# Both halves of a pair's scatter moved between the next pair's gate and up products, in a two-layer trunk with a mixture of experts

## The chip, the cores and the metric

One core of one Trainium2 chip runs the whole kernel. The metric is the device time of one execution in microseconds (us), from the first to the last instruction; the time before is the median of three executions.

## The reference

256 tokens (128 of a prompt, 128 of a sample) of width 1024 pass two layers. The first layer mixes tokens by differential attention and spatial gating, the second by centred pooling. Each layer ends with a mixture of 16 experts, of which every token uses two, all in float32:

```python
gates = jnp.sum(jax.nn.one_hot(e_idx, N_EXPERTS, dtype=jnp.float32) * wts[..., None], axis=1)
g = jnp.einsum('td,edf->tef', t, w_gate)          # 1024 -> 512 for each expert
u = jnp.einsum('td,edf->tef', t, w_up)
a = jax.nn.silu(g) * u * gates[:, :, None].astype(t.dtype)
return jnp.einsum('tef,efd->td', a, w_down).reshape(B, S, D)
...
x = x + g2 * moe(h, router_w, router_b, w_gate[l], w_up[l], w_down[l])
```

## The kernel before

The 16 experts of a layer are worked as 8 pairs, each expert with 64 token slots, so that a pair fills 128 rows. The tokens of a pair are gathered by an indirect DMA and transposed on TensorE (PE); then come the gate, up and down products, and last a scatter, which multiplies the pair's output by a map of gates and adds it into four PSUM banks (0 to 3) that hold the layer's sum for all tokens. The scatter has two halves, one for each group of 128 tokens. It is not done in the pair's own turn but in the next pair's, between that pair's up and down products, and for the last pair behind its down product. Weights come through a ring of 9 slots of 2 MB; a pair has 6 such units (two each of gate, up and down), and a slot is loaded again once the product that read it is done. PE waits for a pair's gate, up and down units separately.

Of the kernel before, what the change touches and what calls it, by code (L numbers as in the profile page):

```python
# [135 lines left out]
def trunk_kernel(nc, x_prompt, x_sample, cache_k, cache_v, c, c_ctx, norm1_g, norm2_g, w_ada, b_ada,  # L136
# [5 lines left out]
    with ExitStack() as ctx:  # L142
# [3 lines left out]
        def sem(name):  # L146
            return ctx.enter_context(nc.semaphore(name))
# [31 lines left out]
        bank = [ctx.enter_context(nc.psum_tensor(f"bank{i}", [P, 512], F32)) for i in range(8)]  # L179
# [92 lines left out]
        gate_done, up_done, silu_done, act_ready = sem("gate_done"), sem("up_done"), sem("silu_done"), sem("act_ready")  # L272
        actT_psum, actT_ready, ST_ready = sem("actT_psum"), sem("actT_ready"), sem("ST_ready")
        down_half = sem("down_half")
        down_done, y_act, y_dve, scat_done = sem("down_done"), sem("y_act"), sem("y_dve"), sem("scat_done")
# [202 lines left out]
        def _(eng):  # L478
# [117 lines left out]
            def gathered_transposes(p):  # L596
                eng.wait_ge(xs_in[p % 2], 16 * (p // 2 + 1))
                src = xs[p % 2]
                for k in range(KD):
                    last = nc.tensor.transpose(bank[6 + k // 4][:, (k % 4) * P:(k % 4 + 1) * P], src[:, k::KD], ident)  # L600
                last.then_inc(xgT_psum, 1)
# [9 lines left out]
            def four_tiles(out, lhs, slots, of, width, nk, first=0):  # L611


                a, b = (SLOT * i for i in slots)
                tiles = ((ring[:, bass.ds(of * (b - a) + a, SLOT)], 0, 32), (ring[:, b:b + SLOT], 32, 64),
                         (ring[:, a:a + SLOT], 64, 96), (ring[:, a:a + SLOT], 96, 128))
                for k in range(nk):
                    for w, c0, c1 in tiles:
                        last = mm(out[c0:c1, :], lhs[:, k, c0:c1], w[:, width * k + first:width * k + first + 512],  # L619
                                  start=k == 0, stop=k == nk - 1, skip_group_check=True)  # L620
                return last

            def project(out, slots, of):
                return four_tiles(out, xg, slots, of, FF, KD)

            def down(slots, of, q):
                return four_tiles(bank[6 + q], actT, slots, of, D, KF, 512 * q)

            def activation_transposes():
                for k in range(KF):  # L630
                    last = nc.tensor.transpose(bank[4][:, k * P:(k + 1) * P], act[:, k::KF], ident)
                return last

            def scatter(n, s):
                for q in range(2):
                    last = mm(bank[2 * s + q][:, :], STg[n % 2][:, s, :], ysb[:, q, :], start=False, stop=False,  # L636
                              skip_group_check=True)
                return last
# [48 lines left out]
            def pair(l, p):  # L687

                start, filled, _ = LAYER[l]
                ln = NPAIR * l  # L690
                slots, landed = [], []
                for j in range(PAIR_UNITS):
                    n = PAIR_UNITS * p + j
                    i = (start + n) % NSLOT
                    slots.append(i)
                    landed.append(16 * (filled[i] + 1 + sum((start + m) % NSLOT == i for m in range(n))))

                def wait_unit(*js):
                    for j in js:
                        eng.wait_ge(w_landed[slots[j]], landed[j])  # L700

                n = ln + p
                eng.wait_ge(xg_act, n + 1)
                eng.wait_ge(xg_dve, n + 1)
                if p == 0:
                    eng.wait_ge(routed, l + 1)
                of = eng.value_load(of_b[0:1, p:p + 1], min_val=0, max_val=1)
                wait_unit(0, 1)
                project(bank[4], slots[0:2], of).then_inc(gate_done, 1)
                wait_unit(2, 3)  # L710
                project(bank[5], slots[2:4], of).then_inc(up_done, 1)
                if p:
                    eng.wait_ge(y_act, n)
                    eng.wait_ge(y_dve, n)
                if p + 1 < NPAIR:
                    gathered_transposes(n + 1)
                if p:
                    eng.wait_ge(ST_ready, n)
                    scatter(n - 1, 0)
                eng.wait_ge(act_ready, n + 1)  # L720
                activation_transposes().then_inc(actT_psum, 1)
                if p:
                    scatter(n - 1, 1).then_inc(scat_done, 1)
                wait_unit(4, 5)
                eng.wait_ge(actT_ready, n + 1)
                eng.wait_ge(xg_act, ln + min(p + 2, NPAIR))
                down(slots[4:6], of, 0).then_inc(down_half, 1)
                eng.wait_ge(xg_dve, ln + min(p + 2, NPAIR))
                down(slots[4:6], of, 1).then_inc(down_done, 1)
                if p == NPAIR - 1:  # L730
                    eng.wait_ge(ST_ready, n + 1)
                    eng.wait_ge(y_act, n + 1)
                    eng.wait_ge(y_dve, n + 1)
                    scatter(n, 0)
                    scatter(n, 1).then_inc(scat_done, 1)
# [7 lines left out]
            def moe(l):  # L743
                eng.wait_ge(counted, l + 1)
                overflow(eng, ovf_pe, OVF_PE, l, overflow_tile(l), before=lambda: before(l))
                if l == 0:
                    eng.wait_ge(mod_ready, 5)
                gathered_transposes(NPAIR * l)
                for p in range(NPAIR):
                    pair(l, p)  # L750
# [712 lines left out]
```

## Time and profile before

| what | before |
|---|---|
| time, median of 3 runs | 790.14 us (786.01 to 790.98) |
| the profiled execution's own time | 785.47 us |
| its span | 783.6 us |
| PE busy | 651.8 us (83%) |
| weight loads of PE (PEld) busy | 245.0 us (31%) |
| VectorE (DVE) busy | 189.7 us (24%) |
| ScalarE (ACT) busy | 101.1 us (13%) |
| mean DMA rate over the span | 365 GB/s |
| gate, up and down units, 32 DMA issues each | 2048.0 KB each |
| chain that ended last, by engine | PE 58%; DMA 25%; DVE 12% |
| chain, line of the three products of a pair (L619) | 31% |
| chain, DMA of up weights | 16% |
| chain, line of the scatter (L636) | 5% |

The chain that ended last is followed back from the last instruction to whatever released each step, so a share in it is time that set the end at that place; busy time alone does not say that. In the 40 slices of the page the DMA engines are 90% busy or more in nearly all slices, and less at the start, between the two layers and at the end. The products of the pairs (L619), the scatter (L636), the transposes of the gathered rows (L600) and of the activation (L631) are all PE work.

### The profile page before, as it was taken

The numbers are of one execution on the slowest core, as the hardware profiler recorded it, in microseconds if no ns is written. First come the engines' busy times: TensorE is split into PE (matmuls) and PEld (weight loads), VectorE is DVE, ScalarE is ACT, GpSimd is POOL, SyncE is SP. The second block draws the span as 40 slices with busy tenths as digits, with TensorE's granted clock in tenths as the row PEclk, the third lists the DMA queues.
The fourth block names the chain that finished last, engine by engine and source line by source line (L and its number), as shares of the span: only waits on it lengthen the run. The fifth ranks groups of instructions, "written<-read, shape, count | busy, mean of one in ns | idle before, by whom it ended". The sixth has DMA issues, their size and how long they took to land.

```text
span 783.6 us, 10551 instructions
## 1 busy us (share of the span) xinstructions
PE 651.8 (83%) x4444; PEld 245.0 (31%) x4447; DVE 189.7 (24%) x509; ACT 101.1 (13%) x202; POOL 18.9 (2%) x26
## 2 busy tenths in 40 slices
PE   3499999798749999889898988343999999888985
PEld 0054445333223333223233224122333332332321
DVE  0457106327630101000010027664000100100103
ACT  0110106212020000000000012211001000000001
POOL 0000000000000000000000000001000000000000
PEclk9689999999859999999999999655999999999998
DMA  8989435979999999999999999962699999999961
GB/s 341 372 317 392 187 125 195 423 305 417 432 401 426 426 426 427 427 427 425 430 427 427 424 416 421 424 283 68 244 422 427 425 424 428 427 427 427 428 258 54
DMA packets 35802, 286.00 MB, mean 365 GB/s; under 512 B 4100, under 2 KB 5892, under 8 KB 17316
## 3 DMA queue, kind: packets, MB, share of 16 engines
q1 hardware_dynamic: 32132, 272.12, 83.5%
q0 software_dynamic: 3040, 11.01, 3.7%
q10 hardware_dynamic: 576, 2.10, 0.7%
q8 instruction: 40, 0.66, 0.3%
q14 instruction: 14, 0.11, 0.0%
HBM read 281.55 MB, written 3.67 MB: 364 GB/s over the span
## 4 chain that ended last, share of the span: by engine, by line
PE 58%; DMA 25%; DVE 12%; issue 3%; ACT 1%; SPq 0%; DVEq 0%; ACTq 0%
PE bank L619 31%; DMA ring<-in_w_up_dram 16%; PE bank L769 9%; PE bank L636 5%; DMA ring<-in_w_gate_dram 4%; DMA ring<-in_w_ada_dram 4%; PE bank L843 3%; PE bank L491 2%; PE bank L600 2%; DVE h L1134 1%; DVE x L1152 1%; DVE work L1146 1%; PE bank L535 1%; DVE h L1120 1%; DVE hT L1266 1%
## 5 line engine op out<-in xcount | busy, mean ns | idle before, releaser
L619 PE MATMUL bank<-ring,work 128*32 128x512 f32 (+1 forms) x3072 | 352.4, 616 | 32.4 <-DMA ring<-in_w_up_dram 20.5
L619 PEld LDWEIGHTS bank<-ring,work 128*32 128x32 f32 x3072 | 100.5, 113 | 279.8 <-issue 279.8
L1317 DVE TENSOR_TENSOR work<-work,bank 128x512 f32<-128x512 f32 x16 | 11.0, 688 | 258.6 <-PE bank L619 258.6
L769 PE MATMUL bank<-ring,hT 128*128 128x512 f32 x160 | 71.0, 606 | 0.8 <-ACT hT L937 0.8
L491 PE MATMUL bank<-ring,condT 128*32 128x512 f32 x384 | 53.2, 696 | 21.3 <-DMA ring<-in_w_ada_dram 20.7
L636 PE MATMUL bank<-hT,work 128*128 128x512 f32 x128 | 60.2, 596 | 1.8 <-DVE hT L1321 1.8
L907 ACT ACTIVATE work<-bank 128x512 f32<-128x512 f32 x53 | 31.0, 597 | 234.4 <-PE bank L600 136.9
L1321 DVE COPY hT<-bank 128x512 f32<-128x512 f32 x16 | 11.1, 692 | 159.7 <-PE bank L619 159.7
L769 PEld LDWEIGHTS bank<-ring,hT 128*128 128x128 f32 x160 | 31.0, 195 | 39.7 <-issue 39.7
L971 ACT ACTIVATE work<-bank 128x512 f32<-128x512 f32 x16 | 9.6, 597 | 162.2 <-PE bank L619 162.2
L636 PEld LDWEIGHTS bank<-hT,work 128*128 128x128 f32 x128 | 22.2, 192 | 21.5 <-issue 21.5
L843 PE MATMUL bank<-ring,hT 128*128 128x512 f32 x64 | 28.7, 599 | 0.0
L491 PEld LDWEIGHTS bank<-ring,condT 128*32 128x32 f32 x384 | 12.2, 120 | 51.0 <-issue 35.9
L506 PE MATMUL bank<-modp,sel_b 32*128 32x512 bf16 x48 | 10.4, 457 | 20.4 <-DVE work L1146 8.7
L591 PE MATMUL bank<-pick,hT 128*128 128x4 bf16 (+1 forms) x64 | 5.8, 191 | 19.2 <-issue 15.5
L535 PE MATMUL bank<-tab,h 128*128 128x128 f32 x64 | 12.4, 353 | 9.6 <-DVE h L1137 9.6
L1146 DVE TENSOR_TENSOR work<-bank,work 128x512 f32<-128x512 f32 x16 | 11.1, 691 | 37.1 <-ACT work L907 36.7
L907 ACT ACTIVATE hT<-bank 128x512 f32<-128x512 f32 x16 | 9.6, 597 | 74.3 <-PE bank L619 74.3
L843 PEld LDWEIGHTS bank<-ring,hT 128*128 128x128 f32 x64 | 11.8, 190 | 14.5 <-issue 14.5
L937 ACT ACTIVATE hT<-bank 128x512 f32<-128x512 f32 x16 | 9.2, 595 | 44.6 <-PE bank L535 44.3
L535 PEld LDWEIGHTS bank<-tab,h 128*128 128x128 f32 x64 | 10.3, 206 | 14.6 <-DVE h L1137 11.9
L1017 ACT ACTIVATE ring<-bank 128x512 f32<-128x512 f32 x10 | 6.0, 598 | 55.7 <-PE bank L769 55.7
(184 smaller groups left out, 358.9 us busy)
## 6 DMA issues: line engine op xcount, KB each, us to landing
ring<-in_w_gate_dram SPq DMA_DIRECT2D x32, 2048.0 KB, 29.6
ring<-in_w_up_dram SPq DMA_DIRECT2D x32, 2048.0 KB, 31.1
ring<-in_w_down_dram SPq DMA_DIRECT2D x32, 2048.0 KB, 30.3
ring<-in_w_ada_dram SPq DMA_DIRECT2D x24, 2048.0 KB, 17.2
ring<-in_w_in_dram SPq DMA_DIRECT2D x5, 2048.0 KB, 20.7
ring<-in_w_out_dram SPq DMA_DIRECT2D x2, 2048.0 KB, 9.6
h_rows<-h POOLq DMA_DIRECT2D x4, 512.0 KB, 9.8
gam<-in_norm_g_dram ACTq DMA_DIRECT2D x3, 512.0 KB, 10.2
```

The costliest lines, as they stand in the source:

```text
L491: mm(bank[ADA_BANK[b]][32 * g:32 * g + 32, :], condT[:, k, :], w[:, g, :], start=k == 0, stop=False, skip_group_check=True)
L506: return mm(out, sel_b[32 * g:32 * g + 32, s * P:(s + 1) * P], modp[32 * g:32 * g + 32, (3 * l + u // 4) % 4, :], start=True, stop=True)
L535: last = nc.tensor.transpose(bank[4 + j][:, kk * P:(kk + 1) * P], h[:, s, 4 * j + kk::KD], ident)
L600: last = nc.tensor.transpose(bank[6 + k // 4][:, (k % 4) * P:(k % 4 + 1) * P], src[:, k::KD], ident)
L619: last = mm(out[c0:c1, :], lhs[:, k, c0:c1], w[:, width * k + first:width * k + first + 512], start=k == 0, stop=k == nk - 1, skip_group_c ...
L636: last = mm(bank[2 * s + q][:, :], STg[n % 2][:, s, :], ysb[:, q, :], start=False, stop=False, skip_group_check=True)
L769: last = mm(bank[i % 2][:, :], hT[:, k, s * P:(s + 1) * P], w[:, k, :], start=k == 0, stop=k == KD - 1)
L843: last = mm(bank[ri][:, :], hT[:, k, s * P:(s + 1) * P], w[:, k, :], start=k == 0, stop=k == KD - 1)
L907: return eng.activation(dst, b[:, cols], ACT.Copy)
L1146: ins = eng.tensor_tensor(tmp, bank[ri % 4][:, :], gate[:, ri % 2, :], ALU.mult)
L1317: eng.tensor_tensor(act, act, bank[5][:, :], ALU.mult).then_inc(act_ready, 1)
L1321: eng.tensor_copy(ysb[:, 1, :], bank[7][:, :]).then_inc(y_dve, 1)
```

## The change

In every pair but a layer's first, the scatter of the pair before, both halves together, moves from behind the up product to between the gate and the up product. Its three waits (for the two copies of the pair's output, and for the scatter map) move with it. The gathered transposes of the next pair and the activation transposes then follow the up product with no scatter between them or behind them. The last pair's own scatter stays where it was.

```diff
                 wait_unit(0, 1)
                 project(bank[4], slots[0:2], of).then_inc(gate_done, 1)
-                wait_unit(2, 3)
-                project(bank[5], slots[2:4], of).then_inc(up_done, 1)
                 if p:
                     eng.wait_ge(y_act, n)
                     eng.wait_ge(y_dve, n)
+                    eng.wait_ge(ST_ready, n)
+                    scatter(n - 1, 0)
+                    scatter(n - 1, 1).then_inc(scat_done, 1)
+                wait_unit(2, 3)
+                project(bank[5], slots[2:4], of).then_inc(up_done, 1)
                 if p + 1 < NPAIR:
                     gathered_transposes(n + 1)
-                if p:
-                    eng.wait_ge(ST_ready, n)
-                    scatter(n - 1, 0)
                 eng.wait_ge(act_ready, n + 1)
                 activation_transposes().then_inc(actT_psum, 1)
-                if p:
-                    scatter(n - 1, 1).then_inc(scat_done, 1)
                 wait_unit(4, 5)
```

## Rows read from the trace of the kernel before

**Rows 1.** Windows: stretch, length, each engine's busy time (instructions), PEclk, DMA share, GB/s.
```profile
613.00:757.00 144.00, 133.03 (x1047) 44.40 (x1049) 11.27 (x19) 11.95 (x20) 2.81 (x3) 0.96 1.00 423
```

**Rows 2.** Chain of waits, second layer, first two pairs: start, length, what.
```profile
562.91 1.10 PE bank L600 x8
...
565.63 20.81 PE bank L619 x192
...
587.53 1.72 PE bank L636 x4
...
591.44 20.74 PE bank L619 x192
```

**Rows 3.** Timeline, last pair of each layer: start, length, instructions, [idle before, releaser].
```profile
443.09 7.07 PE L619 MATMUL bank<-ring,work 128*32 x64 [1.74 <-DMA ring<-in_w_up_dram]
...
749.37 8.66 PE L619 MATMUL bank<-ring,work 128*32 x64 [2.71 <-DMA ring<-in_w_up_dram]
...
762.07 7.07 PE L619 MATMUL bank<-ring,work 128*32 x64
```

## The prediction

> The experts' stage is bound by the weight stream: the DMA engines are fully busy at 423 GB/s [rows 1], so a pair's six units of 2048 KB take about 29.7 us, while PE needs 25.81 us for a pair when nothing makes it wait (565.63 to 591.44) [rows 2].
>
> The change removes no work. Up to now the scatter (two halves of 1.72 us) fills the wait for the activation: up ends at 586.44 and down starts at 591.44 [rows 2]. The first pair has no scatter, and shows the new order behind up: 2.72 us from up's end (562.91) to down (565.63) [rows 2]. A full pair then costs PE 3.44 + 2.72 instead of 5.00 us, about 1.2 us more, so 27.0 us, which still hides under 29.7 us of weights. The up slots come free 3.4 us later, which the queued loads should cover.
>
> What counts is the last pair, where PE waits for the up weights. In the second layer it stands idle 2.71 us, and up then takes 8.66 instead of 7.07 us [rows 3]. The scatter fills that idle time: gate ends at 746.66, scatter at 750.1, up at 757.2, and down starts 2.3 to 2.7 us later, at about 759.7 instead of 762.07, a gain of 2.4 us [rows 3]. In the first layer the idle time is 1.74 us, so up starts 1.7 us later than 443.09, and what is saved behind up pays for that: nothing gained [rows 3]. The sum is 2.4 us out of 790.14.
>
> The strongest way to the other side is that PE and not DMA sets the pace, through slots that come free too late: then 14 pairs lose 1.2 us each, and the time is about 807 us.
>
> I predict 787.7 us, with a range of 783.5 to 791.5 us. The chances are 0.07 for faster by over 1%, 0.88 for within 1%, and 0.05 for slower by over 1%.

## The result, and the profile after

The change made the kernel faster by a third of a per cent.

| what | before | after |
|---|---|---|
| time, median (22 runs of each, on the same chips) | 787.24 us (784.98 to 791.68) | 785.39 us (781.9 to 787.84) |
| ratio of after to before, 95% interval | 1 | 0.9964 (0.995 to 0.9978) |
| the profiled execution's own time | 785.47 us | 783.23 us |
| its span | 783.6 us | 781.4 us |
| chain that ended last, by engine | PE 58%; DMA 25% | PE 61%; DMA 20% |
| chain, line of the scatter (L636) | 5% | 6% |

The ratio is worth 2.8 us of 787.24 (1.7 to 3.9); the two profiled spans differ by 2.2 us.

The stretch of [rows 1] in the windows of the kernel after (stretch, length, busy time of PE, PEld, DVE, ACT and POOL, granted PE clock, DMA share, GB/s):

```profile
613.00:757.00 144.00, 135.81 (x1104) 50.54 (x1092) 11.96 (x20) 11.66 (x20) 2.81 (x3) 1.00 1.00 423
```

The weight stream runs as it did, at 423 GB/s with the DMA engines fully busy. PE is busy 135.8 instead of 133.0 us of the 144, and its granted clock is 1.00 instead of 0.96.

The chain of waits of the kernel after, second layer, first pairs, which answers to [rows 2] (start, length, what):

```profile
562.83 1.10 PE bank L600 x8
563.96 1.16 ACT work L905 x2
565.55 13.94 PE bank L619 x128
579.49 3.63 PE bank L636 x8
583.12 7.00 PE bank L619 x64
590.12 1.10 PE bank L600 x8
591.25 1.15 ACT work L905 x2
592.75 13.94 PE bank L619 x128
```

A pair that waits for no weights now reads down and next gate (13.94 us), scatter (3.63 us), up (7.00 us), and then a pause in which PE has only transposes and ScalarE's two copies stand in the chain: 2.63 us from 590.12 to 592.75. One pair takes 592.75 - 565.55 = 27.20 us, where it took 25.81 us.

The last pair of each layer in the timeline of the kernel after, which answers to [rows 3] (start, length, instructions, idle time before and its releaser):

```profile
433.15 7.07 PE L619 MATMUL bank<-ring,work 128*32 x64 [0.73 <-DMA ring<-in_w_gate_dram]
...
443.79 7.07 PE L619 MATMUL bank<-ring,work 128*32 x64
...
453.57 7.07 PE L619 MATMUL bank<-ring,work 128*32 x64 [1.07 <-ACT work L905]
...
739.54 7.07 PE L619 MATMUL bank<-ring,work 128*32 x64 [1.96 <-DMA ring<-in_w_gate_dram]
746.54 3.70 PE L636 MATMUL bank<-hT,work 128*128 128x512 f32 x8
750.17 7.07 PE L619 MATMUL bank<-ring,work 128*32 x64
...
758.13 0.75 PE L631 MATMUL bank<-tab,work 128*128 128x128 f32 x4 [0.88 <-DVE work L1315]
759.87 7.07 PE L619 MATMUL bank<-ring,work 128*32 x64 [0.99 <-ACT work L905]
```

In the same timeline of the kernel before, down of the first layer's last pair and gate of the second layer's:

```profile
454.19 7.07 PE L619 MATMUL bank<-ring,work 128*32 x64
...
739.59 7.07 PE L619 MATMUL bank<-ring,work 128*32 x64 [0.50 <-DMA ring<-in_w_gate_dram]
```

In the second layer gate starts at 739.54 us, when its weights have landed; it started at 739.59 before. The scatter stands where PE was idle, up no longer waits for its weights, and down starts at 759.87 instead of 762.07 us. These 2.20 us are the whole difference of the two spans.

In the first layer down starts at 453.57 instead of 454.19, which is 0.62 us earlier. In these two executions that lead is lost on the way to the second layer's experts, where the first pair's up product ends at 562.83 us, and ended at 562.91 before. The lead still stands when the second layer's pooling products start (484.21 instead of 484.84 us). The windows of these products, kernel before and then kernel after:

```profile
484.80:493.80 9.00, 8.96 (x50) 7.86 (x50) 1.82 (x3) 1.20 (x2) 0.00 (x0) 1.00 1.00 423
484.20:494.80 10.60, 10.59 (x50) 9.17 (x50) 1.79 (x3) 1.20 (x2) 0.00 (x0) 0.84 1.01 425
```

They took 8.96 us at a granted clock of 1.00 before and 10.63 us at 0.84 after. The first pair's gate and up products then made up 0.88 us of that, with 15.24 instead of 16.12 us.

What happens to PE's clock around the up product of the second layer's last pair is seen in the windows. The kernel before, PE's wait and the first part of up:

```profile
746.70:749.30 2.60, 0.00 (x0) 0.00 (x0) 0.00 (x0) 0.60 (x1) 0.00 (x0) 0.98 1.01 429
749.40:752.70 3.30, 3.30 (x16) 0.78 (x20) 0.00 (x0) 0.00 (x0) 0.00 (x0) 0.51 1.04 442
```

The kernel after, scatter and the first part of up:

```profile
746.60:750.20 3.60, 3.60 (x14) 1.41 (x13) 0.00 (x0) 0.60 (x1) 0.00 (x0) 1.00 1.02 432
750.20:753.40 3.20, 3.20 (x33) 1.04 (x36) 0.00 (x0) 0.00 (x0) 0.00 (x0) 1.00 0.99 420
```

Before, up began at half the clock (0.51, its level of 1.2 GHz) and got 16 matmuls done in 3.3 us; after, it runs at the full clock (1.00, 2.4 GHz), with 33 in 3.2 us.

### The profile page after: what moved, and what is told of

Its sections match the earlier page's. It is cut to its first block, busy times and chain, and to the rows that moved or that the text cites. A ratio compares the mean times of both kernels' runs of the same rounds, so it can differ in the third digit from the quotient of the medians.

```text
span 781.4 us, 10553 instructions
## 1 busy us (share of the span) xinstructions
PE 650.7 (83%) x4446; PEld 251.8 (32%) x4447; DVE 189.8 (24%) x509; ACT 100.2 (13%) x202; POOL 18.9 (2%) x26
## 4 chain that ended last, share of the span: by engine, by line
PE 61%; DMA 20%; DVE 12%; issue 4%; ACT 3%; SPq 0%; DVEq 0%; ACTq 0%
PE bank L619 33%; DMA ring<-in_w_gate_dram 12%; PE bank L767 9%; PE bank L636 6%; DMA ring<-in_w_ada_dram 4%; DMA ring<-in_w_down_dram 4%; PE bank L841 3%; PE bank L491 3%; ACT work L905 2%; PE bank L600 2%; DVE h L1132 1%; DVE x L1150 1%; DVE work L1144 1%; DVE h L1118 1%; PE bank L535 1%
## 5 line engine op out<-in xcount | busy, mean ns | idle before, releaser
L619 PE MATMUL bank<-ring,work 128*32 128x512 f32 (+1 forms) x3072 | 345.4, 604 | 30.6 <-ACT work L905 15.3
L619 PEld LDWEIGHTS bank<-ring,work 128*32 128x32 f32 x3072 | 103.1, 111 | 258.3 <-issue 258.2
L636 PE MATMUL bank<-hT,work 128*128 128x512 f32 x128 | 59.1, 605 | 1.8 <-DVE hT L1319 1.8
L636 PEld LDWEIGHTS bank<-hT,work 128*128 128x128 f32 x128 | 23.0, 189 | 38.3 <-issue 38.3
```

## The experiments

Theory: the gain lies in the last pair of the second layer alone, where the scatter fills PE's wait for the up weights; the cost of the new order in the other pairs is hidden under the weight stream. Rivals: the gain is spread over all pairs; or the new order is better for PE by itself.

### The new order in the last pair alone

```diff
+early = p == NPAIR - 1          # scatter between gate and up
+if early:
+    ...
 wait_unit(2, 3)
 project(bank[5], slots[2:4], of).then_inc(up_done, 1)
-if p:
+if p and not early:
```

> The new order in the last pair of each layer alone, the old one in pairs 1 to 6. Theory (the whole gain lies in the last pair of the second layer, where the scatter fills PE's wait for the up weights): the gate units of that pair land at about 739.5 us whatever the order, down starts at about 759.9 instead of 762.1, and the time is 0.9975 of the kernel before, as good as the full change (0.9964). Rival (the gain is spread over the pairs, since PE's clock no longer falls in their waits: granted clock 0.96 before and 1.00 after between 613 and 757 us): one pair in seven of the gain, a ratio of 0.9995.

Measured: ratio 0.9978 (0.9961 to 0.9996). The last pair of the second layer, in its timeline:

```profile
742.34 7.07 PE L619 MATMUL bank<-ring,work 128*32 x64 [0.50 <-DMA ring<-in_w_gate_dram]
749.35 3.70 PE L636 MATMUL bank<-hT,work 128*128 128x512 f32 x8
752.98 7.07 PE L619 MATMUL bank<-ring,work 128*32 x64
...
762.67 8.75 PE L619 MATMUL bank<-ring,work 128*32 x64 [0.99 <-ACT work L914]
```

The weights landed 2.8 us later in this execution, so absolute times do not compare; the distance from gate's start to down's start does: 20.33 us, the same as with the full change (739.54 to 759.87), where it was 22.48 us before (739.59 to 762.07). Behind it down took 8.75 instead of 7.07 us, so in this execution 1.68 of the 2.15 us were lost again. In the first layer the last pair gained nothing: down started at 454.36 us, and at 454.19 before. One pair of seven brings 0.22 of the 0.36%, and the intervals overlap. The 0.9995 of a gain spread over the pairs lies just inside the interval, so this time does not reject it; the next kernel does.

### The new order in all other pairs

```diff
+early = 0 < p < NPAIR - 1
```

> The new order in pairs 1 to 6 of each layer, the old one in the last pair. Theory (only the last pair counts): the last gate still starts at about 739.5 us, PE then stands idle some 2.7 us ahead of up, down starts at about 762, and the ratio to the kernel before is 1.000, give or take 0.001. Rival (gain spread over the pairs): 0.997.

Measured: ratio 0.9994 (0.9973 to 1.0016). In its timeline of the last pair of the second layer:

```profile
740.75 7.07 PE L619 MATMUL bank<-ring,work 128*32 x64 [1.95 <-DMA ring<-in_w_gate_dram]
750.53 8.59 PE L619 MATMUL bank<-ring,work 128*32 x64 [2.71 <-DMA ring<-in_w_up_dram]
...
763.16 7.08 PE L619 MATMUL bank<-ring,work 128*32 x64
```

Idle time, slow up product and distance (22.41 us from gate to down) are those of before. Six pairs of seven in the new order bring nothing that can be measured: the interval takes in 1, and leaves out the full change's 0.9964 and, narrowly, the 0.997 of a gain spread over the pairs. Both kernels change both layers, so the times do not part the first layer from the second; that rests on the traces.

### Both orders with half of each weight unit loaded

The same edit in the kernel before and in the changed one:

```diff
-eng.dma_start(slot(i), expert_weights(w, l, p + NPAIR * (j % 2), k)).then_inc(w_landed[i], 16)
+eng.dma_start(slot(i, SLOT // 2),
+              expert_weights(w, l, p + NPAIR * (j % 2), k)[:, 0:SLOT // 2]).then_inc(w_landed[i], 16)
```

> The kernel before, with only the first half of each of the experts' weight units loaded (1 MB instead of 2 MB, the rest of the slot keeps what it held), so that the weight stream needs about 15 us for a pair. Theory: PE never waits for weights in the pairs, a pair takes 25.8 us, and the experts' stages are set by PE alone. To be compared with the new order under the same halved loads.

> The changed kernel, with only the first half of each of the experts' weight units loaded. Theory (each pair costs PE 1.4 us more in the new order, 27.2 instead of 25.8 us, and only the weight stream at about 29.7 us a pair hides it): 6 pairs lose 1.4 us each and the last pair 2.2 us, so about 21 us over both layers more than the old order under the same halved loads. Rival (the new order is better for PE by itself, by its clock or by fewer stalls): equal or faster than the old order with halved loads.

Measured: 746.84 us in the old order and 768.36 us in the new one, one run of each, so the new order is 21.5 us slower (spans 745.0 and 766.5 us), where the 22 runs of the kernel before lie within 6.7 us of each other. The old order's timeline, second layer, where PE waits for nothing:

```profile
570.01 20.81 PE L619 MATMUL bank<-ring,work 128*32 x192
...
595.75 20.81 PE L619 MATMUL bank<-ring,work 128*32 x192
```

The new order's:

```profile
579.81 13.94 PE L619 MATMUL bank<-ring,work 128*32 x128 [0.99 <-ACT work L905]
...
607.01 13.94 PE L619 MATMUL bank<-ring,work 128*32 x128 [0.99 <-ACT work L905]
```

A pair takes 25.74 us in the old order and 27.20 us in the new one. The cost is real, and it shows as soon as the weights come fast enough. The rival of an order that is better for PE falls.

### The old order, with PE kept busy ahead of the last up product

```diff
 project(bank[4], slots[0:2], of).then_inc(gate_done, 1)
+if l and p == NPAIR - 1:
+    for i in range(12):
+        mm(bank[i % 4][:, :], zero_b[:, 0:P], zero_b[:, :], start=False, stop=False,
+           skip_group_check=True)
```

> The kernel before with its old order throughout; only the last pair of the second layer has 12 small products of zeros (bf16, 512 columns, about 0.22 us each) between its gate and its up product, added into banks 0 to 3, so that PE works through the 2.7 us in which it waited for the up weights. Theory (1.6 of the 2.2 us that the change gains there is the up product at full clock, the rest is the scatter moved out from behind it): granted clock 1.00 instead of 0.51 at up's start, up takes 7.1 instead of 8.66 us, down starts about 20.9 us behind gate instead of 22.5, and the ratio to the kernel before is 0.998. Rival (up is slow because its weights or their landing hold it up, not by its clock): up still takes 8.7 us, down starts 22.5 us behind gate, ratio 1.000.

Measured: ratio 0.9985 (0.9964 to 1.0006). The interval takes in 1, so the time decides nothing. Its timeline, second layer, last pair, from the down product of the pair before, which runs on into gate, to its own down product (one of the 12 small records is missing):

```profile
735.66 13.94 PE L619 MATMUL bank<-ring,work 128*32 x128
749.76 2.54 PE L712 MATMUL bank<-zero_b 128*128 128x512 bf16 x11 [0.16 <-issue]
752.23 7.08 PE L619 MATMUL bank<-ring,work 128*32 x64
...
763.34 7.07 PE L619 MATMUL bank<-ring,work 128*32 x64
```

The window of the zeros and of up's start:

```profile
749.00:753.00 4.00, 3.84 (x27) 1.38 (x24) 0.00 (x0) 0.60 (x1) 0.00 (x0) 1.00 0.99 414
```

Up begins at a granted clock of 1.00 and takes 7.08 us. From gate's end to down's start it is 13.74 us (749.60 to 763.34), where it was 15.41 before (746.66 to 762.07) and is 13.26 with the change (746.61 to 759.87). But the wait that the zeros filled was not the 2.71 us of before. In this execution gate followed the down product ahead of it without a gap, 1.23 us after its weights had landed (741.30 us in the trace), and the up weights landed at 751.09 us, 1.49 us after gate's end; without the zeros PE would have waited about 1.7 us, an estimate from up's start 0.23 us behind the landing in the kernel before. Waits of 1.73 and 1.74 us, in the first layers of this kernel and of the kernel before, left up at 7.07 us without any zeros. So it is not shown that zeros keep the clock up.

That the clock and not the landing made up slow is shown by the kernel with the new order in all other pairs. In each layer of it up of the last pair started 0.23 us behind the landing of its weights; it took 7.07 us at a granted clock of 1.00 in the first layer, and 8.59 us at 0.54 in the second (the windows stand in the last section).

## Why the prediction was right

The main cause of the measured outcome, 0.36% less time (ratio 0.9964, interval 0.995 to 0.9978), is the last pair of a layer, and in the profiled executions that of the second layer. Its gate product starts with the landing of its weights in either order (739.54 and 739.59 us), and its down product starts 20.33 instead of 22.48 us after gate's start. Of these 2.15 us 1.59 are PE's clock, which no longer falls to half ahead of the up product, and 0.56 the moved work. With the new order in the last pair of each layer alone, that distance was 20.33 us and the ratio 0.9978 (0.9961 to 0.9996); with the new order in all the other pairs it was 22.41 us and the ratio 0.9994 (0.9973 to 1.0016).

Point by point:

- **The weight stream hides a dearer pair: right, and its size a little low.** The prediction gave a pair 27.0 us of PE work, 1.2 us more than before, against 29.7 us of weights. The trace shows 27.20 us, 1.39 more: the scatter takes 3.63 us where 3.44 was taken, and the pause behind up 2.63 to 2.72 us. That the cost is real and only hidden was shown by loading half of each weight unit: then the new order took 768.36 us and the old one 746.84. With full units the DMA engines moved 423 GB/s in either order, so up slots that come free later, behind the scatter, starved nothing. The Trainium skill, page "DMA: Bandwidth & Descriptors", section "Where 436 GB/s comes from", gives 435.2 GB/s as the ceiling of the ports into the on-chip memory on trn2; the 423 GB/s of the trace, over 144 us with the DMA engines fully busy, lie just under it. Windows of some 3 us read up to 442 GB/s, at a DMA share of 1.04; with a share over 1 they are too short for this comparison.
- **The gain of 2.4 us in the second layer's last pair: right, a little high.** Down was to start at about 759.7 us and started at 759.87. The prediction's own terms, up's end at 757.2 us and 2.72 us behind it, add up to 759.9 and a gain of 2.2 us; and its "2.3 to 2.7 us later" must read earlier. Counted from gate's end, three terms make the 2.15 us: up starts 0.85 us later, since the scatter (3.56 us to up's start) is longer than the wait that it fills (2.71 us); up takes 7.07 instead of 8.66 us, which saves 1.59; and from up's end to down's start it is 2.63 instead of 4.04 us, which saves 1.41. Little more was to be had at this spot: the last down weights landed at 758.84 us, so down could have started some 0.8 us earlier at most (an estimate, with the 0.23 us from landing to start seen at the up product).
- **A term that was in the sum without its name.** The prediction set up at 7.07 us once the idle time was filled, and did not say what made it 8.66 us. It is the clock: up began at a granted clock of 0.51 (1.2 GHz) after 2.71 us of idle PE, and at 1.00 (2.4 GHz) after the scatter. That it is not the weights, which had only just landed, is shown with the new order in all pairs but the last: there up started 0.23 us behind the landing in both layers, and took 7.07 us at a clock of 1.00 in one and 8.59 us at 0.54 in the other. The Trainium skill, page "TensorE: Matmul & The Clock Gate", section "What's actually happening", states these two levels, 1.2 GHz for an idle PE and 2.4 GHz for a busy one; the trace agrees, with 0.51 and 1.00. Without the clock's term the last pair would have gained 0.56 us. Nor does the old order always meet the long wait: with the old order throughout and 12 small products of zeros ahead of that up product, gate ran 1.23 us behind its weights, which left up a wait of about 1.7 us (an estimate), and such waits left up at 7.07 us elsewhere (1.73 and 1.74 us). In executions of that kind the change would have less to gain; how many there are was not measured.
- **Nothing gained in the first layer: not so at the spot, open for the time.** The prediction let up start 1.7 us later than 443.09 us and the time saved behind up pay for that. Up started 0.70 us later, because gate no longer queued behind the work of the pair before it but started when its weights had landed (433.15 us), and down started 0.62 us earlier. With the new order in the last pair alone gate still queued, and down started 0.17 us later than before, as the prediction had it. The 0.62 us were lost in the profiled execution when the second layer's pooling products took 10.63 instead of 8.96 us, at a granted clock of 0.84 instead of 1.00. They took 10.63 us as well in a kernel whose first layer kept the old order (the one with products of zeros), so the new order is not needed for that loss. Whether the 0.62 us count in other executions stays open: 2.15 and 0.62 us would make 2.77 of the 2.8 us that the ratio is worth, but its interval, 1.7 to 3.9 us, holds 2.15 alone as well.
- **The level.** The forecast of 787.7 us stood on 790.14 us, a median of three runs. Over 22 runs the kernel before took 787.24, so the forecast came out 2.3 us above the measured 785.39 us, although the gain was of the right size. The range of 783.5 to 791.5 us held no change too, so that the time fell inside it says little for the mechanism.

The prediction's strongest way to a slower kernel was that PE sets the pace, 14 pairs at 1.2 us or 17 us in all. Halved loads made that real, at 21.5 us. In the two traces the 14 pairs cost 22.6 us (12 of them about 1.5 us each, the last pair of each layer 2.35); the second layer's last down product cost 1.70 more, with 8.77 instead of 7.07 us, and 2.9 us came back outside the pairs.

## What to carry to other kernels

Where a stream of weights sets the pace, put work that is ready ahead of a wait for the stream, not behind it, and judge the move at the last wait of the stream: with the new order in the other pairs alone no gain could be measured (0.9994, 0.9973 to 1.0016). Price a filled wait in two terms, the work that moves (here 0.56 us, 1.41 saved behind the product and 0.85 lost ahead of it) and the clock that PE starts with behind the wait (here 1.59 us). Before calling a dearer loop free, compare its PE time with the stream's for one turn (27.20 and 29.7 us), because the order turns into a loss once the stream is faster. Before trusting a run that fills a wait, read how long the wait was in that run.

## What the runs showed of the hardware that was not expected

The length of an idle stretch alone does not decide whether PE's clock falls. In the kernel with the new order in all pairs but the last, up of the last pair waited 2.69 us in the first layer and then took 7.07 us, and 2.71 us in the second layer and then took 8.59 us. In the kernel before two up products of one layer do the same after shorter waits:

```profile
690.40 8.77 PE L619 MATMUL bank<-ring,work 128*32 x64 [1.97 <-DMA ring<-in_w_up_dram]
...
720.01 7.07 PE L619 MATMUL bank<-ring,work 128*32 x64 [1.98 <-DMA ring<-in_w_up_dram]
```

In the kernel with the new order in all pairs but the last, the granted clock in the first 3.3 us of the last pair's up, first layer and then second layer:

```profile
444.20:447.50 3.30, 3.30 (x32) 1.04 (x36) 0.00 (x0) 0.00 (x0) 0.00 (x0) 1.00 0.99 422
...
750.60:753.90 3.30, 3.30 (x20) 0.85 (x24) 0.00 (x0) 0.00 (x0) 0.00 (x0) 0.54 1.00 427
```

The new order has a weak spot of the same kind: behind up PE is idle twice, 0.88 and 0.99 us, with 0.75 us of transposes between. In the profile of the change the down product behind them kept the full clock, but with the new order in the last pair alone it took 8.75 us, and these are the windows of the pause and of down's first part:

```profile
760.00:762.60 2.60, 0.80 (x8) 0.56 (x4) 0.69 (x1) 0.60 (x1) 0.00 (x0) 1.00 0.09 38
762.70:766.00 3.30, 3.30 (x16) 0.78 (x20) 0.00 (x0) 0.00 (x0) 0.00 (x0) 0.50 0.00 0
```

So the 1.6 us that the clock gives back at the up product can be lost again at the down product. Among the profiles of the three kernels with the new order in the last pair, the second layer's down product was slow in two (8.75 us here, 8.77 with halved loads) and took 7.07 us in the change itself; the first layer's took 7.07 us in all three. How often it happens in other executions was not measured.
